# A hybrid decoder layer on eight cores: attention beside the convolutions, half of the merge beside DeltaNet, weight conversion in three stages

## The chip, the cores and the metric

The program runs on the 8 cores of one Trainium2 chip. The batch of 16 sequences is split over them, two sequences of 2048 tokens to a core; every core runs the same program on its own sequences and converts the same weights for itself. The cores exchange nothing. The metric is the device time of the slowest core in microseconds, as a median of several runs.

## The reference

One decoder layer: an adaptive RMSNorm, two token mixers side by side (sliding-window attention and a gated DeltaNet), each projected and gated, then an output projection, then a GeGLU MLP with a short convolution. What the change touches is the mixer:

```python
def hybrid_mixer(h, w_in, ...):
    proj = h @ w_in
    aq, ak, av, dqkv, dz, dbeta, da, gate_a, gate_d = jnp.split(proj, splits, axis=-1)
    y_attn = sliding_window_gqa(aq, ak, av, attn_sinks, rel_bias)     # blocks of 128 queries, this and the previous block's keys
    y_dn = gated_deltanet(dqkv, dbeta, da, dz, dn_conv_w, ...)
    merged = sigmoid(gate_a) * (y_attn @ w_attn_branch) + sigmoid(gate_d) * (y_dn @ w_dn_branch)
    return merged @ w_out

def gated_deltanet(qkv, beta_logits, a_logits, z, conv_w, a_log, dt_bias, norm_w):
    qkv = silu(causal_depthwise_conv(qkv, conv_w))                    # 4 taps
    q, k, v = jnp.split(qkv, 3, axis=-1)
    q, k = l2_normalize(q), l2_normalize(k)
    ...
    o = chunk_gated_delta_rule(q, k, v, g, beta)
    return rms_norm(o, norm_w) * silu(z)
```

## The kernel before

A core goes through 8 tiles of 512 tokens, four for each of its two sequences. Activations lie transposed (channels on partitions, 512 tokens along the row), so that a projection is eight matmuls of 128x512 over the contraction and a drain. All on-chip data lies in one tensor, `arena`, and all accumulators in eight banks `ps`, of which six are handed out in turn by `psum()` and two, `psA`, are kept for attention's output. The kernel records each engine's instructions in the order in which the Python code calls them, and inserts semaphore waits from what each instruction reads and writes; every engine then runs its own list in order. So the order of the code is the order of each queue, and an instruction that waits holds up all behind it on its engine. Since one helper (L140) records every compute instruction, rows of the profile all carry that line; L152 is the helper for DMAs.

A tile goes through these stages:

- the norm and the projections of q, k, v and the two gates of the recurrence;
- the convolution stage (`conv_task`, 12 tasks for q, k and v of 4 heads). One task: 8 matmuls; ACT copies the result times one tap and saves the last 3 columns (Copy, small copy); DVE adds the other taps in 6 SCALAR_TENSOR_TENSOR steps; ACT Silu and Square; a matmul with ones; ACT Ln; ACT Exp; DVE multiply. The v tasks end with the Silu;
- `z`: 32 matmuls and 4 Silus;
- attention (`attn_task`) and DeltaNet (`dn_task`) together. Attention takes a block of 128 queries in four steps: scores, bias (DVE add) and Exp and the product with V for one group of heads, the same for the other group, the division by the denominator (6 small DVE steps), and a transpose with a copy. DeltaNet has a task for each block of 128 tokens in 17 steps; steps 5 to 11 (the levels of a triangular inverse) are 12 matmuls of 128x128 with one ACT copy and two DVE steps. GpSimd (POOL) makes `kw` and `ktl` in step 3; `kw` is first read in step 13;
- the merge: for each of 8 column blocks, 4 matmuls for the branch and 8 for its gate, a Sigmoid and a product, first for attention (`m1`), then for DeltaNet, where POOL adds the two into `mT`: 192 matmuls of 128x512;
- the output projection with its norm, and the MLP.

`run_tasks` interleaves tasks: it goes round all active tasks, oldest first, and lets each do one step; in a round it admits one new task of each class, up to that class's limit. A round of the convolution stage thus holds, in this order, the Exp of one task, the Ln of the next, Silu and Square of the next, and the matmuls, the Copy and the taps of the newest. With four tasks at once, the 12 convolution tasks take 13 rounds. Of DeltaNet's tasks two run at once, so a tile has two pairs, one after the other.

The weights arrive as float32. At the start POOL issues DMAs that convert them to bfloat16 into DRAM buffers (`wsc_q`, ..., 52 DMAs); where two DMAs write one buffer, the second waits for the first. SP then loads a unit of them at a time into four slots, three ahead (`W.acquire`). At the start of each sequence POOL also clears the state and the convolution's halos (`memset`), and in the first sequence these stand behind all 52 DMAs.

Of the kernel before, what the change touches and what calls it, by code (L numbers as in the profile page):

```python
# [47 lines left out]
class Prog:  # L48
# [95 lines left out]
        self._commit(op, rb, wb)  # L144
        return op

    def dma(self, eng, out, in_, key, is_output=False, **kw):
        op = Op()
        op.eng = eng
        op.is_dma = True  # L150
        op.needed = False
        op.fn = lambda e, out=out, in_=in_, kw=kw: e.dma_start(out=out, in_=in_, **kw)  # L152
        rb, wb = self._record(op, [in_], [out])
        c = self.dma_counts.get(key, 0) + 16
        self.dma_counts[key] = c
        op.stream = "dma:" + key
        op.count = c
        self._commit(op, rb, wb)
        if is_output:
            self.out_dma.append((op.stream, c))  # L160
        return op
# [83 lines left out]
def build_program(ntiles=NSEQ * NT, dbg=(), stop=None):  # L245
# [25 lines left out]
    with contextlib.ExitStack() as st:  # L271
# [118 lines left out]
        junk = alloc([D], BF16)  # L390

        units = []

# [31 lines left out]
            add_unit(f"dn{j}", [(lambda u, nfc=nfc: v3(u, nfc, 1024),  # L425
                                 w_dn[4 * j * 128:(4 * j + nfc) * 128, :].rearrange("(fc p) n -> p fc n", p=128))], n=nfc * 1024)
        unit_ap = {name: u for name, u, _ in units}
        for name, u, srcs in units:
            for f, s_ in srcs:
                p.dma("pool", f(u), s_, key="cv_" + name)  # L430

        def load_unit(name):
            def ld(slot, key):
# [68 lines left out]

        ada_vec(0)
        ada_vec(1)

        ov_save = state["off"]
        raug = alloc([8])
# [17 lines left out]
        state["off"] = ov_save  # L525

        OV = state["off"]
        m1 = alloc([KC, T])
        xn = [m1[:, 2 * b:2 * b + 2, :].rearrange("p a t -> p (a t)") for b in range(NB)]
        state["off"] = OV  # L530
        DK_ = 2
        dF = [[alloc([4, 128]) for _ in range(2)] for _ in range(DK_)]
        state["off"] = OV + KC * T * 4
        OV1 = state["off"]
        qT = alloc([4, T], BF16)
        yaT = alloc([4, T], BF16)
# [13 lines left out]
        ends.append(state["off"]); state["off"] = OV2  # L550
        sc_r = Ring([512], F32, 2)
        pT_r = Ring([4, 128], BF16, 4)
        yat_r = Ring([512], BF16, 2)
        DN_NAMES = ["ktok", "vtok", "qd", "AqkT", "A", "Xa", "Xb", "Pa", "Pb", "PTa", "PTb", "TbT", "kw", "ktl", "nwT"]
        Dset = []
        for j in range(DK_):
# [54 lines left out]
        def prenorm_to_uT(xt, wcol, shv, s):  # L611
            ss = small.next()[:, 0:NB]
            for b in range(NB):
                act(junk, xt[:, b, :], AF.Square, accum_out=ss[:, b:b + 1])
            r = rstd_from_ss(ss, NB, 1.0 / D)
            for b in range(NB):
                act(xn[b], xt[:, b, :], AF.Copy, scale=r[:, b:b + 1])
            for kc in range(KC):
                ps = psum()
                for b in range(NB):  # L620
                    tr(ps[:, b * 128:(b + 1) * 128], xn[b][:, kc * 128:(kc + 1) * 128], ident)
                act(uT[:, kc, :], ps[:, :], AF.Identity, bias=modcol(shv)[:, kc, s:s + 1], scale=wcol[:, kc:kc + 1])

        def postnorm_residual(xt, b, phs, gw, ytr):
            ss2 = small.next()[:, 0:2]
            for hf in range(2):
                act(junk[:, 0:512], phs[hf][:, :], AF.Square, accum_out=ss2[:, hf:hf + 1])
# [23 lines left out]
        def stage(name):  # L651
            if stop == name:
                raise _Stop()

        tile_no = 0
        try:
          stage('P')
          for s in range(NSEQ):
# [7 lines left out]
            for ti in range(NT):  # L666
# [44 lines left out]
                def conv_task(ui, hh, dst):  # L711
# [30 lines left out]
                        act(acc, acc, AF.Exp, scale=-0.5, bias=(-0.5 * float(np.log(128.0)) if ui == 0 else 0.0))  # L742
                        tt("dve", dst[:, hh, :], slv, acc, ALU.mult)
                    return gen

                run_tasks([("B", BK_, conv_task(ui, hh, dst)) for ui, dst in enumerate((dqT, dkT, dvT)) for hh in range(4)])
                sl = W.acquire("z")
                wu = v3(sl, 8, 512)
                for hh in range(4):
                    ps = psum()  # L750
                    for kc in range(KC):
                        mm(ps[:, :], wu[:, kc, hh * 128:(hh + 1) * 128], uT[:, kc, :], start=(kc == 0), stop=(kc == KC - 1))
                    act(szT[:, hh, :], ps[:, :], AF.Silu)
                if "dqT" in dbg and tile_no == 0:
                    dbg_dump("dqT", dqT, [128, 4, T])
                    dbg_dump("dkT", dkT, [128, 4, T])
                    dbg_dump("dvT", dvT, [128, 4, T])
                stage('B')

                def attn_task(j):  # L760
                    for b in range(NB):
# [176 lines left out]
                for pas, (wn, gn, srcT) in enumerate((("wa", "ga", yaT), ("wd", "gd", ydT))):  # L938
                    for hf in range(2):
                        wb_ = v3(W.acquire(f"{wn}{hf}"), 4, 512)  # L940
                        wg = v3(W.acquire(f"{gn}{hf}"), 8, 512)
                        for cc in range(4):
                            c = hf * 4 + cc
                            pb_ = psum()
                            for kc in range(4):
                                mm(pb_[:, :], wb_[:, kc, cc * 128:(cc + 1) * 128], srcT[:, kc, :], start=(kc == 0), stop=(kc == 3))
                            pg_ = psum()
                            for kc in range(KC):
                                mm(pg_[:, :], wg[:, kc, cc * 128:(cc + 1) * 128], uT[:, kc, :], start=(kc == 0), stop=(kc == KC - 1))
                            sg = sc_r.next()  # L950
                            act(sg, pg_[:, :], AF.Sigmoid)
                            if pas == 0:
                                tt("dve", m1[:, c, :], pb_[:, :], sg, ALU.mult)
                            else:
                                tt("dve", sg, pb_[:, :], sg, ALU.mult)
                                tt("pool", mT[:, c, :], sg, m1[:, c, :], ALU.add)
# [129 lines left out]
```

How the kernel before makes its waits and increments, by code:

```python
                def body(eng):  # L187
                    waited = {}
                    for o in self.ops[e]:
                        for s, c in o.deps.items():
                            v = c if s.startswith("dma:") else final[(s, c)]
                            if waited.get(s, 0) < v:
                                eng.wait_ge(sems[s], v)
                                waited[s] = v
                        ins = o.fn(eng)
                        if o.is_dma:
                            ins.then_inc(sems[o.stream], 16)
                        elif o.needed:
                            ins.then_inc(sems[e], 1)
                    if e == "sp":
                        for s, c in self.out_dma:
                            if waited.get(s, 0) < c:
                                eng.wait_ge(sems[s], c)
                                waited[s] = c
```

## Time and profile before

| | |
|---|---|
| runs | 4306.56 us median of 3 (4302.0 to 4459.9) |
| profiled execution | 4307.07 us, its slowest core's span 4305.5 us |
| the other cores | 4290.8 to 4301.7 us |
| busy, share of the span | TensorE (PE) 64%, DVE 46%, ACT 42%, POOL 14% |
| mean granted TensorE clock | 0.776 of full speed |
| table loads on ACT | 211, 1.28 us each |

The page gives for each engine the time in which it was busy, and for a stretch of time (windows) the same with the granted clock. No engine is busy all the time, so what counts is, stage by stage, which engine waits for which. The timeline shows instructions in order of time with the idle time of the engine before them and what ended it. Times in the trace are microseconds from the start of the span.

### The profile page before, as it was taken

The page shows a single profiled execution, that of the slowest core. Times are in us where ns is not written, and L with a number is a line of the kernel's source. Part 1 is how long each engine was busy: PE and PEld are TensorE (multiplying, and loading weights), DVE is VectorE, ACT ScalarE, POOL GpSimd, SP SyncE. Part 2 cuts the span into 40 slices and gives each one's busy share as a digit, 9 for nine tenths or more (in the row PEclk, how much of TensorE's full clock was granted, in tenths as well). Part 3 has the DMA queues.
Part 4 walks back from the last instruction along what each step waited for, and adds up shares of the span by engine and source line. Part 5 has one row for each costly group of instructions (what it writes and reads, how often), then busy time and mean ns, then how long its engine had stood idle before and what let it go on. Part 6 is the DMA issues. An engine that isn't in the chain of part 4 may idle for free.

```text
span 4305.5 us, 49076 instructions; the slowest of 8 cores (4290.8 to 4305.5 us)
## 1 busy us (share of the span) xinstructions
PE 2738.2 (64%) x14254; PEld 1480.1 (34%) x14254; DVE 1971.4 (46%) x4012; ACT 1822.7 (42%) x3450; POOL 583.5 (14%) x448
## 2 busy tenths in 40 slices
PE   5203589855776558755776558755776557755775
PEld 5101356423432243223432244323432243223432
DVE  0003633525463463725463463725464463725464
ACT  0104423255353644355353644345353644345352
POOL 1010011100121002200121002200121002200121
PEclk9756577876798768976798768976798758976798
DMA  9978034320122103220122102220122202220132
GB/s 149 149 94 117 1 108 138 122 98 25 69 98 95 72 1 108 103 98 25 67 100 93 74 1 106 99 104 25 50 108 88 88 1 98 106 86 25 50 108 74
DMA packets 124056, 346.75 MB, mean 81 GB/s; under 512 B 16227, under 2 KB 78835, under 8 KB 96148
## 3 DMA queue, kind: packets, MB, share of 16 engines
q1 hardware_dynamic: 75092, 312.14, 20.8%
q0 software_dynamic: 48704, 31.48, 7.3%
q8 instruction: 122, 2.00, 0.2%
q14 instruction: 138, 1.13, 0.1%
HBM read 358.27 MB, written 48.27 MB: 94 GB/s over the span
## 4 chain that ended last, share of the span: by engine, by line
DVE 32%; PE 30%; ACT 16%; issue 12%; DMA 4%; another core or an unknown queue 3%; DVEq 1%; POOL 1%; ACTq 0%; POOLq 0%
DVE arena L140 32%; PE ps L140 30%; ACT arena L140 13%; ACT L140 3%; DMA wsc_up<-w_up 2%; DMA wsc_q<-w_in 1%; DVEq L193 1%; POOL arena L140 1%; DMA wsc_kvg<-w_in 0%; ACTq L193 0%; POOL wsc_up L152 0%; POOL wsc_dn L152 0%; POOLq L176 0%; POOL wsc_wo L152 0%
## 5 line engine op out<-in xcount | busy, mean ns | idle before, releaser
L140 PE MATMUL ps<-arena 128*128 128x512 bf16 (+6 forms) x14254 | 2738.2, 354 | 1541.5 <-ACT arena L140 1015.2
L140 PEld LDWEIGHTS ps<-arena 128*128 128x128 bf16 (+1 forms) x14254 | 1480.1, 131 | 2799.1 <-issue 2034.3
L140 DVE SCALAR_TENSOR_TENSOR arena<-ps,arena 128x510 f32<-128x510 f32 (+4 forms) x1248 | 875.5, 706 | 487.2 <-ACT arena L140 414.5
L140 ACT ACTIVATE arena<-ps 128x512 bf16<-128x512 f32 (+5 forms) x1336 | 579.9, 440 | 1106.8 <-PE ps L140 912.8
L140 POOL TENSOR_TENSOR arena<-arena 128x512 bf16<-128x512 f32 (+2 forms) x368 | 533.2, 1453 | 3312.6 <-ACT arena L140 1533.1
L140 ACT ACTIVATE arena<-arena 128x512 f32<-128x512 f32 (+7 forms) x1135 | 612.6, 567 | 840.2 <-DVE arena L140 808.4
L140 DVE TENSOR_TENSOR arena<-ps,arena 128x512 f32<-128x512 f32 (+5 forms) x746 | 413.9, 574 | 555.2 <-PE ps L140 416.4
L140 ACT ACT_TABLE_LOAD x211 | 270.7, 1283 | 495.7 <-DVE arena L140 444.5
L140 DVE SCALAR_TENSOR_TENSOR arena<-arena 128x2 f32<-128x2 f32 (+4 forms) x1028 | 325.3, 316 | 272.6 <-POOL arena L140 164.0
L140 ACT ACTIVATE arena<-ps,arena 128x512 f32<-128x512 f32 (+1 forms) x576 | 398.9, 699 | 28.7 <-PE ps L140 23.0
L140 DVE TENSOR_TENSOR arena<-arena 128x512 bf16<-128x512 f32 (+5 forms) x236 | 158.2, 670 | 428.5 <-ACT arena L140 426.8
L140 DVE CAST arena<-ps 128x512 bf16<-128x512 f32 x168 | 114.9, 684 | 196.9 <-PE ps L140 196.7
L140 DVE COPY arena<-ps 128x4 f32<-128x4 f32 (+2 forms) x101 | 41.1, 433 | 165.1 <-PE ps L140 123.2
L140 DVE SCALAR_TENSOR_TENSOR arena<-arena,ps 128x128 f32<-128x128 f32 x128 | 44.4, 347 | 80.0 <-PE ps L140 70.0
L140 DVE TENSOR_SCALAR arena<-arena 128x4 f32<-128x4 f32 (+1 forms) x145 | 24.1, 166 | 69.2 <-ACT arena L140 58.6
L140 DVE RECIPROCAL arena<-arena 128x4 f32<-128x4 f32 (+1 forms) x144 | 24.7, 171 | 60.5 <-ACT arena L140 53.6
L152 POOL DMA_DIRECT2D wsc_up<-w_up x22 | 19.9, 946 | 239.2 <-DMA wsc_up<-w_up 230.6
L140 ACT ACTIVATION_READ_ACCUMULATOR arena<-ps 128x1 f32 x128 | 24.9, 194 | 0.0
L140 DVE COPY arena<-arena 128x512 f32<-128x512 f32 (+1 forms) x64 | 21.6, 352 | 5.0 <-PE ps L140 4.1
L140 POOL COPY arena<-arena 128x128 bf16<-128x128 bf16 x16 | 4.7, 291 | 89.7 <-PE ps L140 89.7
L152 POOL DMA_DIRECT2D wsc_q<-w_in x8 | 6.8, 851 | 55.2 <-DMA wsc_q<-w_in 54.3
L140 ACT ACTIVATION_READ_ACCUMULATOR arena<-arena 128x1 f32 x64 | 11.9, 186 | 0.0
(18 smaller groups left out, 28.1 us busy)
## 6 DMA issues: line engine op xcount, KB each, us to landing
arena<-wsc_up SPq DMA_DIRECT2D x88, 1024.0 KB, 4.8
arena<-wsc_dn SPq DMA_DIRECT2D x40, 1024.0 KB, 4.8
arena<-ada_w SPq DMA_DIRECT2D x24, 1024.0 KB, 7.2
arena<-x SPq DMA_DIRECT2D x8, 2048.0 KB, 9.2
arena<-wsc_ga SPq DMA_DIRECT2D x16, 1024.0 KB, 4.8
arena<-wsc_gd SPq DMA_DIRECT2D x16, 1024.0 KB, 7.0
arena<-wsc_wo SPq DMA_DIRECT2D x16, 1024.0 KB, 5.6
out<-arena SPq DMA_DIRECT2D x8, 2048.0 KB, 8.0
```

The lines of the kernel that those rows point to most:

```text
L140: op.fn = lambda e, meth=meth, kw=kw: getattr(e, meth)(**kw)
L152: op.fn = lambda e, out=out, in_=in_, kw=kw: e.dma_start(out=out, in_=in_, **kw)
L193: eng.wait_ge(sems[s], v)
```

## The change

The order of the stages in a tile is changed, and with it the place of some buffers:

- `attn_task` is taken out of the DeltaNet stage and runs in the convolution stage, ahead of the convolution tasks in each round; `z` follows both.
- The attention half of the merge becomes a task (`mergeA_task`, 8 steps of 12 matmuls, a Sigmoid and a product) that runs beside DeltaNet's tasks; the other half stays where it was.
- The conversions of weights are issued in three parts: q to z at the start; the gates, branches and output projection after the second `ada_vec`; the 22 of `w_up` after `z` of the first tile, and the 6 of `w_dn` after its DeltaNet stage. Each part's DMAs wait for the last matmul recorded before them. The clearing of the state now stands ahead of the last two parts on POOL.
- `m1` is held in bfloat16; the throw-away output of the norms goes into buffers that exist anyway; attention's and merge's small buffers get places of their own.

```diff
+    def dma(self, eng, out, in_, key, is_output=False, after=(), **kw):
...
+        for o_ in after:
+            if op.deps.get(o_.stream, 0) < o_.count:
+                op.deps[o_.stream] = o_.count
...
-        for name, u, srcs in units:
-            for f, s_ in srcs:
-                p.dma("pool", f(u), s_, key="cv_" + name)
+        def convert(names, after=()):
+            for name, u, srcs in units:
+                if name in names:
+                    for f, s_ in srcs:
+                        p.dma("pool", f(u), s_, key="cv_" + name, after=after)
+        def last_pe():
+            return [p.ops["pe"][-1]] if p.ops["pe"] else []
+        convert(["q", "kvg", "dq", "dk", "dv", "z"])
...
         ada_vec(1)
+        convert(["wa0", "ga0", "wa1", "ga1", "wd0", "gd0", "wd1", "gd1", "wo0", "wo1"], after=last_pe())
...
-                run_tasks([("B", BK_, conv_task(ui, hh, dst)) for ui, dst in enumerate((dqT, dkT, dvT)) for hh in range(4)])
-                sl = W.acquire("z")
...
-                run_tasks([("C", 1, attn_task)] + [("D", DK_, dn_task(b)) for b in range(NB)])
+                def mergeA_task(j):
+                    for hf in range(2):
+                        wb_ = v3(W.acquire(f"wa{hf}"), 4, 512)
+                        wg = v3(W.acquire(f"ga{hf}"), 8, 512)
+                        for cc in range(4):
+                            c = hf * 4 + cc
+                            pb_ = psum()
+                            for kc in range(4):
+                                mm(pb_[:, :], wb_[:, kc, cc * 128:(cc + 1) * 128], yaT[:, kc, :], start=(kc == 0), stop=(kc == 3))
+                            pg_ = psum()
+                            for kc in range(KC):
+                                mm(pg_[:, :], wg[:, kc, cc * 128:(cc + 1) * 128], uT[:, kc, :], start=(kc == 0), stop=(kc == KC - 1))
+                            sg = sg_r.next()
+                            act(sg, pg_[:, :], AF.Sigmoid)
+                            tt("dve", m1[:, c, :], pb_[:, :], sg, ALU.mult)
+                            yield
+                run_tasks([("C", 1, attn_task)] + [("B", BK_, conv_task(ui, hh, dst)) for ui, dst in enumerate((dqT, dkT, dvT)) for hh in range(4)])
+                sl = W.acquire("z")
...
+                if tile_no == 0:
+                    convert([f"up{j}" for j in range(11)], after=last_pe())
+                run_tasks([("D", DK_, dn_task(b)) for b in range(NB)] + [("E", 1, mergeA_task)])
+                if tile_no == 0:
+                    convert([f"dn{j}" for j in range(6)], after=last_pe())
```

Three places show how the instructions stand. The first is ACT in the convolution stage, one round: before, the Exp of one task, the Ln of the next, Silu, Square, Copy and the small copy. (`s_dve` and the like are the semaphores of the engine waited for.)

```order
L140 ACTIVATE arena<-arena 128x512
L140 ACTIVATE arena<-ps 128x512 [waits s_pe]
L140 ACTIVATE arena<-arena 128x512 [waits s_dve]
L140 ACTIVATE arena<-arena 128x512 [waits s_act]
L140 ACTIVATE arena<-ps,arena 128x512 [waits s_pe]
L140 ACTIVATE arena<-ps 128x3 [waits s_act]
```

The same place in the changed kernel, a round in which attention has scores:

```order
L140 ACTIVATE arena<-arena 128x512 [waits s_dve] x2
L140 ACTIVATE arena<-arena 128x512
L140 ACTIVATE arena<-ps 128x512 [waits s_pe]
L140 ACTIVATE arena<-arena 128x512
L140 ACTIVATE arena<-arena 128x512 [waits s_act]
L140 ACTIVATE arena<-ps,arena 128x512 [waits s_pe]
L140 ACTIVATE arena<-ps 128x3 [waits s_act]
```

Attention's two Exps now stand ahead of the round's Exp and Ln, and each of the two waits for a DVE add; on DVE these adds stand behind the taps of the round before.

The second place is PE in a round of DeltaNet's levels with merge's new task, in the changed kernel: one task's three products, merge's branch and gate, and the first two products of the other task.

```order
L140 MATMUL ps0<-arena 128x128 x4
L140 MATMUL ps1<-arena 128x128 x4
L140 MATMUL ps2<-arena 128x128 x4
L140 MATMUL ps3<-arena 128x512 x4
L140 MATMUL ps4<-arena 128x512 x8
L140 MATMUL ps5<-arena 128x128 x4
L140 MATMUL ps0<-arena 128x128 x4
```

Before, such a round of the first pair held attention's scores (two of 128x512) and its products with V in that place; 12 matmuls of 128x512 stand there now.

The third is POOL's list at the start, before:

```order
L152 DMA wsc_wo<-w_o 1024x1x512 x2
L152 DMA wsc_up<-w_up 1024x1x256 x22
L152 DMA wsc_dn<-w_dn 512x1x1024 x5
L152 DMA wsc_dn<-w_dn 128x2x1024
L140 MEMSET arena 128x512 x2
L140 MEMSET arena 128x36
L140 MEMSET arena 128x88
L140 TENSOR_TENSOR arena<-arena 128x512 x4
```

and in the changed kernel:

```order
L152 DMA wsc_wo<-w_o 1024x1x512 x2
L140 MEMSET arena 128x512 x2
L140 MEMSET arena 128x36
L140 MEMSET arena 128x88
L140 COPY arena<-arena 128x128
L140 COPY arena<-arena 128x2x64
L152 DMA wsc_up<-w_up 1024x1x256 x22
L140 TENSOR_TENSOR arena<-arena 128x512 x8
L152 DMA wsc_dn<-w_dn 512x1x1024 x5
L152 DMA wsc_dn<-w_dn 128x2x1024
```

The clearing moved ahead of `w_up`'s 22 DMAs, and these now stand between attention's last copies and the `kw` and `ktl` (TENSOR_TENSOR) of the first tile's DeltaNet.

## Rows read from the trace of the kernel before

**Rows 1.** The page's chain of work that ended last, by engine.

```profile
DVE 32%; PE 30%; ACT 16%; issue 12%; DMA 4%; another core or an unknown queue 3%; DVEq 1%; POOL 1%; ACTq 0%; POOLq 0%
```

**Rows 2.** Windows, fourth tile; length, busy PE, PEld, DVE, ACT, POOL, clock, DMA, GB/s.

```profile
1895.00:1974.00 79.00, 40.39 (x122) 14.46 (x122) 39.83 (x82) 54.32 (x78) 0.00 (x0) 0.75 0.13 45
...
1980.00:2054.00 74.00, 41.40 (x330) 29.68 (x328) 44.92 (x101) 32.06 (x68) 5.55 (x6) 0.59 0.00 1
2054.00:2106.00 52.00, 30.01 (x249) 23.43 (x250) 35.00 (x70) 23.74 (x54) 4.97 (x4) 0.60 0.00 1
2106.00:2149.00 43.00, 43.00 (x195) 19.23 (x194) 12.79 (x19) 11.68 (x19) 8.85 (x7) 0.97 0.37 129
```

**Rows 3.** Timeline, one round of the convolution stage, fourth tile.

```profile
1906.50 1.28 ACT L140 ACT_TABLE_LOAD   x1 [1.70 <-DVE arena L140]
1907.80 1.35 ACT L140 ACTIVATE arena<-arena 128x512 f32<-128x512 f32 x2
1909.05 0.67 ACT L140 ACTIVATE arena<-ps,arena 128x512 f32<-128x512 f32 x1
...
1909.29 3.16 PE L140 MATMUL ps<-arena 128*128 128x512 bf16 x9 [3.10 <-ACT arena L140]
...
1910.00 1.28 ACT L140 ACT_TABLE_LOAD   x1
1910.09 0.75 DVE L140 SCALAR_TENSOR_TENSOR arena<-ps,arena 128x509 f32<-128x509 f32 x1 [3.67 <-ACT arena L140]
...
1911.83 0.58 ACT L140 ACTIVATE arena<-ps 128x512 f32<-128x512 f32 x1
...
1913.59 1.28 ACT L140 ACT_TABLE_LOAD   x1 [1.18 <-DVE arena L140]
```

**Rows 4.** Timeline, same tile: attention's first adds, DeltaNet's first matmuls, two of attention's Exps.

```profile
1973.94 1.29 DVE L140 TENSOR_TENSOR arena<-ps,arena 128x512 f32<-128x512 f32 x2
...
1979.30 2.69 PE L140 MATMUL ps<-arena 128*128 128x65 bf16 x19 [0.30 <-ACT arena L140]
...
1982.66 1.23 ACT L140 ACTIVATE arena<-arena 128x512 bf16<-128x512 f32 x2 [0.38 <-DVE arena L140]
```

**Rows 5.** Groups, the fourth tile: ACT's table loads.

```profile
L140 ACT ACT_TABLE_LOAD x26 | 33.4, 1283 | 22.7 <-DVE arena L140 18.0 <-PE ps L140 4.6
```

**Rows 6.** Timeline of the DeltaNet stage: POOL's `kw` and `ktl` of each pair's first task.

```profile
1988.10 2.48 POOL L140 TENSOR_TENSOR arena<-arena 128x512 bf16<-128x512 bf16 x2 [119.92 <-ACT arena L140]
...
2062.69 2.48 POOL L140 TENSOR_TENSOR arena<-arena 128x512 bf16<-128x512 bf16 x2 [51.40 <-PE ps L140]
```

**Rows 7.** Timeline, DVE in two levels of the second pair, one task's cast in each.

```profile
2083.57 0.68 DVE L140 CAST arena<-ps 128x512 bf16<-128x512 f32 x1
...
2085.96 0.68 DVE L140 CAST arena<-ps 128x512 bf16<-128x512 f32 x1
```

**Rows 8.** Timeline, PE in the merge of that tile.

```profile
2104.97 44.88 PE L140 MATMUL ps<-arena 128*128 128x512 bf16 x200 [3.16 <-ACT arena L140]
```

**Rows 9.** Timeline of the start: POOL's conversions and clearing, ACT's and DVE's first convolution.

```profile
257.45 1.70 POOL L152 DMA_DIRECT2D wsc_up<-w_up  x2 [11.41 <-DMA wsc_up<-w_up]
...
350.83 0.83 POOL L152 DMA_DIRECT2D wsc_up<-w_up  x1 [8.18 <-DMA wsc_up<-w_up]
...
355.30 1.88 POOL L140 MEMSET arena<- 128x512 f32 x4
...
191.48 0.69 ACT L140 ACTIVATE arena<-ps,arena 128x512 f32<-128x512 f32 x1
...
357.24 0.22 DVE L140 SCALAR_TENSOR_TENSOR arena<-arena 128x3 f32<-128x3 f32 x1 [163.96 <-POOL arena L140]
```

**Rows 10.** DMA issues up to 400 us: the conversion of `z`.

```profile
wsc_z<-w_in POOLq DMA_DIRECT2D x1, 1024.0 KB, 51.3
```

**Rows 11.** Windows of the first tile: its merge, and the `ada_vec` behind it.

```profile
565.00:609.00 44.00, 44.00 (x201) 20.00 (x199) 13.42 (x20) 11.92 (x19) 8.85 (x7) 0.96 0.37 122
609.00:632.00 23.00, 22.18 (x123) 22.09 (x122) 1.13 (x4) 0.15 (x1) 1.26 (x1) 0.59 0.67 224
```

More of the change, by code:

```diff
@@ L145, in I @@
         return op
-    def dma(self, eng, out, in_, key, is_output=False, **kw):
+    def dma(self, eng, out, in_, key, is_output=False, after=(), **kw):
         op = Op()
@@ L389, in build_program @@
         small = Ring([64], F32, 12)
-        junk = alloc([D], BF16)
         units = []
@@ L527, in build_program @@
         OV = state["off"]
-        m1 = alloc([KC, T])
-        xn = [m1[:, 2 * b:2 * b + 2, :].rearrange("p a t -> p (a t)") for b in range(NB)]
-        state["off"] = OV
+        r0 = alloc([4096])
+        xn = [r0[:, b * 1024:(b + 1) * 1024] for b in range(NB)]
         DK_ = 2
-        dF = [[alloc([4, 128]) for _ in range(2)] for _ in range(DK_)]
-        state["off"] = OV + KC * T * 4
+        dF = [[r0[:, (2 * j + i) * 512:(2 * j + i + 1) * 512].rearrange("p (h i) -> p h i", h=4) for i in range(2)] for j in range(DK_)]
+        m1 = r0[:, 2048:4096].bitcast(BF16).rearrange("p (c t) -> p c t", c=KC)
+        junkF = r0[:, 0:256].bitcast(BF16)
         OV1 = state["off"]
@@ L549, in build_program @@
         Bset = [dict(acc=alloc([T]), sl=alloc([T]), sqb=alloc([T], BF16)) for _ in range(BK_)]
-        ends.append(state["off"]); state["off"] = OV2
         sc_r = Ring([512], F32, 2)
@@ L553, in build_program @@
         yat_r = Ring([512], BF16, 2)
+        ends.append(state["off"]); state["off"] = OV2
+        sg_r = Ring([512], F32, 2)
         DN_NAMES = ["ktok", "vtok", "qd", "AqkT", "A", "Xa", "Xb", "Pa", "Pb", "PTa", "PTb", "TbT", "kw", "ktl", "nwT"]
@@ L613, in prenorm_to_uT @@
             for b in range(NB):
-                act(junk, xt[:, b, :], AF.Square, accum_out=ss[:, b:b + 1])
+                act(xn[b][:, 0:512].bitcast(BF16), xt[:, b, :], AF.Square, accum_out=ss[:, b:b + 1])
             r = rstd_from_ss(ss, NB, 1.0 / D)
@@ L626, in postnorm_residual @@
             for hf in range(2):
-                act(junk[:, 0:512], phs[hf][:, :], AF.Square, accum_out=ss2[:, hf:hf + 1])
+                act(junkF, phs[hf][:, :], AF.Square, accum_out=ss2[:, hf:hf + 1])
             ss = small.next()[:, 0:1]
@@ L744, in conv_task @@
                     return gen
-                run_tasks([("B", BK_, conv_task(ui, hh, dst)) for ui, dst in enumerate((dqT, dkT, dvT)) for hh in range(4)])
-                sl = W.acquire("z")
[L748 to L758, printed above, removed]
                 def attn_task(j):
@@ L930, in dn_task @@
                     return gen
-                run_tasks([("C", 1, attn_task)] + [("D", DK_, dn_task(b)) for b in range(NB)])
+                def mergeA_task(j):
[16 more added lines that the diff above has]
+                sl = W.acquire("z")
+                wu = v3(sl, 8, 512)
+                for hh in range(4):
+                    ps = psum()
+                    for kc in range(KC):
+                        mm(ps[:, :], wu[:, kc, hh * 128:(hh + 1) * 128], uT[:, kc, :], start=(kc == 0), stop=(kc == KC - 1))
+                    act(szT[:, hh, :], ps[:, :], AF.Silu)
+                if tile_no == 0:
+                    convert([f"up{j}" for j in range(11)], after=last_pe())
+                stage('B')
+                run_tasks([("D", DK_, dn_task(b)) for b in range(NB)] + [("E", 1, mergeA_task)])
+                if tile_no == 0:
+                    convert([f"dn{j}" for j in range(6)], after=last_pe())
                 if "yaT" in dbg and tile_no <= 1:
@@ L937, in build_program @@
                 stage('D')
[L938 to L956, printed above, removed]
+                for hf in range(2):
+                    wb_ = v3(W.acquire(f"wd{hf}"), 4, 512)
+                    wg = v3(W.acquire(f"gd{hf}"), 8, 512)
+                    for cc in range(4):
+                        c = hf * 4 + cc
+                        pb_ = psum()
+                        for kc in range(4):
+                            mm(pb_[:, :], wb_[:, kc, cc * 128:(cc + 1) * 128], ydT[:, kc, :], start=(kc == 0), stop=(kc == 3))
+                        pg_ = psum()
+                        for kc in range(KC):
+                            mm(pg_[:, :], wg[:, kc, cc * 128:(cc + 1) * 128], uT[:, kc, :], start=(kc == 0), stop=(kc == KC - 1))
+                        sg = sg_r.next()
+                        act(sg, pg_[:, :], AF.Sigmoid)
+                        tt("dve", sg, pb_[:, :], sg, ALU.mult)
+                        tt("pool", mT[:, c, :], sg, m1[:, c, :], ALU.add)
                 if "mT" in dbg and tile_no == 0:
```

## The prediction

> **What bounds the kernel now.** I read the chain of waits first [rows 1]: DVE, PE and ACT share it at 32, 30 and 16%, so no engine is the bound and each stage has to be read by itself. Then windows, stage by stage, of a tile in the middle [rows 2]: the engines' busy times there fall short of the stretch everywhere but in the merge (43.0 of 43 us on PE). So a stage before the merge lasts as long as its waits. The timeline shows which.
>
> A round of the convolution stage is a loop between ACT and DVE [rows 3]. From one Silu's table load (1906.50) to the next (1913.59) it takes 7.09 us: load 1.28, Silu and Square 1.35, Copy 0.67, small copy and hand-over 0.4, then DVE's six taps from 1910.09 to about 1913.5. Under the taps, ACT does the other load, Exp and Ln (done at 1912.4): they cost nothing. Of PE's 9 matmuls (3.16 us) nothing shows. The stage takes 79 us, and DeltaNet's first matmuls come at about 1979.7 [rows 4], 85 us after its start.
>
> Of DeltaNet's pairs the first has attention beside it, the second has nothing. `kw` of the first starts at 1988.1, of the second at 2062.7 [rows 6]: the first pair takes 74.6 us. The second starts 8 us ahead of its `kw`, at 2054.5, and ends with the merge's start, at 2105.6 [rows 2, 8]: 51 us. In its levels a round takes 2.39 us [rows 7], filled by DVE.
>
> The merge is PE alone, 0.224 us for a matmul (44.88 for 200) [rows 8].
>
> **The change, per tile.** *Attention into the convolutions.* Its two Exps of a round wait for two DVE adds that stand behind the taps. So ACT's group of Exp and Ln, hidden under the taps now, starts only when the taps are done. Counted from the taps' end in such a round: 0.1 + half of the two adds' 1.29 [rows 4], load 1.28 and two Exps 1.23 [rows 3, 4] give 3.4. Then the 8 products with V (19 matmuls of that stretch took 2.69 [rows 4], so 8 take 1.1) to 4.5, the matmul with ones 0.35 (3.16 over 9), and only behind these the newest task's 8 matmuls, 2.8 to 3.4, to about 8.3. On ACT the Ln can end at 5.6, then load 1.28 and Silu with Square 1.35 end at 8.3 too. Copy and hand-over 1.1 bring the taps to 9.4, and their 3.4 to 12.9: 5.8 us more than 7.09. Four rounds are of this kind (rounds 4, 5, 8, 9): 23. Round 0 has the same chain ahead of its Copy without the load: 7. Round 1 needs no load for its Exps, since Ln and Exp come without one between them now: 4. Rounds with attention's division (6 small DVE steps, some 2 us) or its transpose have room beside ACT's 3.3 and cost nothing; without that cover they would cost 2 each.
>
> At the end, two more rounds of scores, the division, the transposes and `z` follow each other: from the last taps, 3.4 for the first Exps, 5 for the second scores, adds, load and Exps, 1.1 for the products, 1.5 for the division and transposes, and `z`'s 32 matmuls at 0.224 with some at the lower clock, 8.6: 19.6. Now it is 5.7, because `z` runs beside the last taps. That is 14 more. Together +48; with the Ln's wait and half of the tail hidden it would be +38, with all matmuls at 0.4 us +54.
>
> *Attention out of DeltaNet:* the first pair becomes like the second, 74.6 to 51, -23.6.
>
> *Half of the merge beside DeltaNet.* The stage after loses 96 matmuls at 0.224: -21.5. What the new task costs in the first pair no row shows. Below, it is nothing: PE is busy 30 of 52 us in a pair [rows 2], and 21.5 would fit. Above, it is 30: in each of 8 rounds 12 matmuls at twice 0.224, 5.4, less the 1.7 of idle PE. I take it by order. In the levels PE gets 12 x 0.224 = 2.7 between the two tasks' products, and DVE's product for merge waits for its Sigmoid with the other task's steps behind it, so a round goes from 2.39 to about 5: +2.6 in three rounds, 8. In the first five rounds the Sigmoids alternate on ACT with DeltaNet's Exps, 10 more table loads of 1.28 [rows 5], on a path that is serial through ACT and DVE: 12. Together +20, range 12 to 30.
>
> So +48 - 23.6 + 20 - 21.5 = +23 for a tile, and for the seven tiles after the first +161. Which loads come is countable: each change of function set in ACT's order, 26 a tile now [rows 5], 40 then, 211 to 323 in all. `m1` in bfloat16 changes no row that waits, since the stage that reads it is PE's.
>
> *A rule against it.* The row: after a table load of 1.28 the next ACTIVATE starts 0.02 us later [rows 3]. The Trainium skill (ScalarE: Activation LUTs, "What ACT_TABLE_LOAD costs" and the rule behind "Table sets: the hidden batching unit") says to batch calls by set, since a switch costs a drain of about 1.38 us besides the load. By the row, 14 more loads a tile are at most 18 us of ACT; by the rule 37 us, so the sum would be 19 us a tile higher. The trace shows no such gap.
>
> **The start.** Now the first convolution's taps wait for the clearing behind all conversions: ACT's first Copy is at 191.5, the second tap at 357.2 [rows 9]. The weights are there earlier: `z`, last of its group, is converted 51 us after its issue at 84 [rows 10]. In the changed kernel the stage starts at 191.5 and, with a tile's 85 + 48 and 3 less because the first block has one key block, DeltaNet starts at 321. There POOL issues `w_up`'s 22 DMAs, of which every second waits for the one before: from 257.45 to 350.83 are nine of eleven such pairs [rows 9], 10.4 each, so 114 in all, to 435. Behind them are `kw` and `ktl`; the first pair needs `kw` in its 13th step, some 45 us after its start, and stands from 366 to 435. This is the new wait in the first tile. Then 15 for the rest of the pair, 51 for the second, 22 for half a merge: 523 against 609 now [rows 11], -86. `w_dn`'s conversions then run beside the `ada_vec` loads, which use 0.67 of the DMA engines already [rows 11]: I give back 15, ends 0 and 31. So -71, ends -86 and -55. If the stand at `kw` had cover, the gain would be 65 higher.
>
> **Sum.** Against the profiled execution's own 4307.07 (span 4305.5; the median of runs, 4306.56, is the same within 0.6): 4307 + 161 - 71 = **4397**, 2.1% slower. With all low ends 4307 + 7 x (38 - 23.6 + 12 - 21.5) - 86 = 4255; with all high ends 4307 + 7 x (54 - 23.6 + 30 - 21.5) - 55 = 4524.
>
> **The rivals.** (A) The merge's matmuls fill idle PE for nothing. For it: PE's 30 of 52 us, and a granted clock of 0.60 there that more work may raise. Against it: levels filled by DVE [rows 7], and Sigmoids between Exps. 20 a tile less from seven tiles: 4257, no measurable change. (B) Not slower at all: attention's Exps hide under the taps as Exp and Ln do now, and only the two adds (1.3) and half of the tail show, +17 instead of +48. For it: ACT is busy 54 of 79 us, DVE 40. Against it: the adds stand behind the taps on DVE. It decides from where attention's place costs less than 35 a tile: there the seven tiles only eat the start's gain. 4397 - 7 x 31 = 4180. (C) The start gives nothing, because `w_up`'s DMAs, now issued when the tile also loads weights, hold POOL some 70 us longer than 114: 4468. (D) The rule on tables holds where sets alternate outside the rows seen so far: 19 in eight tiles, 4549.
>
> **How the numbers follow.** Forecast 0.58, A 0.14, B 0.10, C 0.13, D 0.05. Two per cent, about what a measurement of this kernel can tell from no change, is 86 us: slower from 4393, faster below 4220. The forecast lies at that line, so its chance splits, 0.30 slower and 0.28 the same. Slower: 0.30 + C + D = 0.48. Faster: B and a little of A, 0.11. The same: 0.41. The range leaves out D and most of B: 4250 to 4510, which are about the ends of the unknown costs.
>
> **What would show it.** In a middle tile: convolution rounds of 12 to 13 us where attention has scores, with ACT idle on DVE ahead of an Exp's load; about 133 us from the stage's start to DeltaNet's first matmul; a first pair of about 71 and a second of 51; a merge of 22; 323 loads. In the first tile: taps from 192 on, POOL in `w_up`'s DMAs until about 435, PE idle ahead of the 13th step. I am wrong if attention's Exp rounds stay near 7 us, if the first pair with merge stays near 51, or if the first tile does not win some 70 us.

## The result, and the profile after

The changed kernel takes 4472.47 us (median of 10 runs, 4458.42 to 4575.94), the kernel before 4307.73 us (10 runs): a ratio of 1.0373, 95% interval 1.0353 to 1.0393. It is slower by 3.7%; 2.1% was forecast. Medians include executions that were slowed on one die and ratios leave them out, so the two need not agree; every ratio below is against runs of the kernel before on the same chip.

The profiled execution took 4459.74 us, 152.7 more than that of before. The start of each tile, taken as ACT's first prenorm step, divides this. The first tile ends at 861.4 (before 893.3): -31.9. The seven others take 3596.7 against 3412.2: +184.5, or 26.4 each. The forecast was -71 and +161.

Page of after: the engines' busy times (the span is 4458.1 us) and the chain of waits by engine.

```profile
PE 2769.3 (62%) x14254; PEld 1446.0 (32%) x14254; DVE 1973.1 (44%) x4012; ACT 1968.2 (44%) x3562; POOL 579.0 (13%) x448
...
PE 32%; DVE 31%; ACT 16%; issue 12%; DMA 7%; DVEq 1%; POOL 1%; ACTq 0%; POOLq 0%; SPq 0%
```

The chain looks much as before [rows 1], with DMA at 7% instead of 4. PE, DVE and POOL are busy within 1.2% as long as before; ACT has 112 more table loads, 144 us. The rest of the added time is waiting. The stages show where.

Windows of after's fourth tile (columns as in rows 2): convolutions with attention; their tail with `z`; DeltaNet's first pair with the half merge; the second pair; the rest of the merge. Then POOL's `kw` and `ktl` of each pair's first task (against rows 6).

```profile
1914.00:2023.00 109.00, 47.87 (x176) 17.25 (x176) 51.18 (x110) 63.51 (x93) 0.99 (x2) 0.68 0.07 27
2023.00:2043.00 20.00, 12.37 (x63) 5.58 (x63) 4.57 (x12) 10.64 (x14) 0.00 (x0) 0.63 0.00 1
2043.00:2115.00 72.00, 48.14 (x338) 27.92 (x336) 36.24 (x72) 40.73 (x70) 4.97 (x4) 0.80 0.19 59
2115.00:2166.00 51.00, 28.95 (x247) 23.27 (x245) 34.64 (x70) 23.06 (x53) 4.97 (x4) 0.63 0.00 1
2166.00:2192.00 26.00, 23.13 (x95) 9.94 (x96) 7.35 (x11) 6.44 (x10) 7.38 (x7) 0.84 0.24 82
```

```profile
2050.85 2.48 POOL L140 TENSOR_TENSOR arena<-arena 128x512 bf16<-128x512 bf16 x2 [84.37 <-ACT arena L140]
...
2123.19 2.48 POOL L140 TENSOR_TENSOR arena<-arena 128x512 bf16<-128x512 bf16 x2 [57.09 <-PE ps L140]
```

From the stage's start to DeltaNet's first matmul (2042.5) it is 128.5 us, where it was 85 [rows 2, 4]. In the first window ACT is busy 63.5 of 109 us and DVE 51.2: the stage got longer by waiting. From `kw` to `kw` the first pair takes 72.3 us (before 74.6), where about 71 was forecast, and the second pair about 51, as forecast. DeltaNet as a whole takes 123.2 us (before 125.9), and from its last matmul to the merge's end it is 26.7 (before 42.7).

Timeline of after, one round of the convolution stage with attention's scores (against rows 3).

```profile
1949.85 1.28 DVE L140 TENSOR_TENSOR arena<-ps,arena 128x512 f32<-128x512 f32 x2
1950.61 1.28 ACT L140 ACT_TABLE_LOAD   x1 [4.21 <-DVE arena L140]
1951.90 1.67 ACT L140 ACTIVATE arena<-arena 128x512 bf16<-128x512 f32 x3
...
1953.19 4.15 PE L140 MATMUL ps<-arena 128*128 128x65 bf16 x18 [0.30 <-ACT arena L140]
...
1954.26 0.60 ACT L140 ACTIVATE arena<-ps 128x512 f32<-128x512 f32 x1 [0.69 <-PE ps L140]
...
1954.88 1.28 ACT L140 ACT_TABLE_LOAD   x1
...
1956.17 1.35 ACT L140 ACTIVATE arena<-arena 128x512 f32<-128x512 f32 x2
...
1957.43 0.67 ACT L140 ACTIVATE arena<-ps,arena 128x512 f32<-128x512 f32 x1
...
1958.46 0.75 DVE L140 SCALAR_TENSOR_TENSOR arena<-ps,arena 128x509 f32<-128x509 f32 x1 [4.10 <-ACT arena L140]
...
1962.57 1.28 ACT L140 ACT_TABLE_LOAD   x1 [4.21 <-DVE arena L140]
```

This is the loop of the prediction. ACT stands 4.21 us until the first add behind the taps is done, then runs load, Exps, Ln, load, Silu with Square and Copy; DVE stands 4.10 us until the Copy. The two engines work one after the other: 11.96 us from load to load, where it was 7.09 and 12.9 was forecast.

The same timeline, PE at the tail of the stage.

```profile
2026.50 0.21 PE L140 MATMUL ps<-arena 128*128 128x65 bf16 x1 [8.10 <-ACT arena L140]
...
2031.05 0.22 PE L140 MATMUL ps<-arena 128*128 128x65 bf16 x1 [2.52 <-ACT arena L140]
...
2033.33 12.93 PE L140 MATMUL ps<-arena 128*128 128x128 bf16 x59 [1.01 <-DVE arena L140]
```

The last two products with V come one after the other, each behind its Exps, and only then `z` (the last row mixes it with DeltaNet's first). From the last tap (2023.8) to `z`'s last matmul (2042.7) it is 18.9 us; 19.6 was forecast.

Groups of after, ACT's table loads, of the whole run and of the fourth tile alone.

```profile
L140 ACT ACT_TABLE_LOAD x323 | 414.4, 1283 | 389.2 <-DVE arena L140 259.3 <-PE ps L140 113.4 <-DMA arena<-cT 13.9
...
L140 ACT ACT_TABLE_LOAD x40 | 51.3, 1283 | 46.6 <-DVE arena L140 32.3 <-PE ps L140 14.0
```

Timeline of after, ACT in the first pair: Sigmoids of the half merge (from `ps`, 0.60) alternate with DeltaNet's small steps, a load ahead of each.

```profile
2044.51 1.28 ACT L140 ACT_TABLE_LOAD   x1 [0.62 <-DVE arena L140]
2045.80 0.21 ACT L140 ACTIVATE arena<-arena 128x4 f32<-128x4 f32 x1
2046.02 1.28 ACT L140 ACT_TABLE_LOAD   x1
2047.31 0.60 ACT L140 ACTIVATE arena<-ps 128x512 f32<-128x512 f32 x1
2047.93 1.28 ACT L140 ACT_TABLE_LOAD   x1
```

Timeline of after, PE at the start of the remaining merge.

```profile
2168.87 6.30 PE L140 MATMUL ps<-arena 128*128 128x512 bf16 x16 [3.21 <-DVE arena L140]
```

Before, PE went from DeltaNet into the merge without a stop [rows 8], since the attention half was ready. That half is gone now, and PE waits 3.21 us for DeltaNet's output.

Timelines of the first tile of after: POOL's first and last conversion of `w_up` and the `kw` behind them; then PE at `ada_vec`, behind the merge.

```profile
322.83 0.83 POOL L152 DMA_DIRECT2D wsc_up<-w_up  x1 [77.47 <-PE ps L140]
...
447.00 0.83 POOL L152 DMA_DIRECT2D wsc_up<-w_up  x1 [8.31 <-DMA wsc_up<-w_up]
447.77 4.11 POOL L140 TENSOR_TENSOR arena<-arena 128x512 bf16<-128x512 bf16 x4
...
561.92 6.96 PE L140 MATMUL ps<-arena 128*128 128x2 f32 x32 [21.80 <-DMA arena<-ada_w]
579.17 20.61 PE L140 MATMUL ps<-arena 128*128 128x2 f32 x96 [10.29 <-DMA arena<-ada_w]
```

POOL stands in `w_up` for 125 us (114 was forecast), and DeltaNet's `kw` behind it. After the merge (540.1) PE waits 21.80 and 10.29 us for the `ada` loads, which share the DMA engines with `w_dn`'s conversions; the output projection starts at 604.3, 64.2 us after the merge. Before it was 27.4 (608.5 to 635.9; windows in rows 11).

### The profile page after: what moved, and what is told of

The parts are those of the page before. It is cut to its first block, busy times and chain, and to the rows that moved or that the text cites. A ratio compares the mean times of both kernels' runs of the same rounds, so it can differ in the third digit from the quotient of the medians.

```text
span 4458.1 us, 48961 instructions; the slowest of 8 cores (4446.0 to 4458.1 us)
## 1 busy us (share of the span) xinstructions
PE 2769.3 (62%) x14254; PEld 1446.0 (32%) x14254; DVE 1973.1 (44%) x4012; ACT 1968.2 (44%) x3562; POOL 579.0 (13%) x448
## 4 chain that ended last, share of the span: by engine, by line
PE 32%; DVE 31%; ACT 16%; issue 12%; DMA 7%; DVEq 1%; POOL 1%; ACTq 0%; POOLq 0%; SPq 0%
PE ps L140 32%; DVE arena L140 31%; ACT arena L140 13%; ACT L140 4%; DMA wsc_up<-w_up 2%; DMA wsc_q<-w_in 1%; DVEq L196 1%; DMA arena<-ada_w 1%; DMA arena<-escr 1%; DMA wsc_kvg<-w_in 1%; POOL arena L140 1%; ACTq L196 0%; DMA arena<-selc 0%; DMA escr<-arena 0%; POOL wsc_up L152 0%
## 5 line engine op out<-in xcount | busy, mean ns | idle before, releaser
L140 PE MATMUL ps<-arena 128*128 128x512 bf16 (+5 forms) x14254 | 2769.3, 353 | 1662.7 <-ACT arena L140 934.5
L140 PEld LDWEIGHTS ps<-arena 128*128 128x128 bf16 (+1 forms) x14254 | 1446.0, 128 | 2985.6 <-issue 2274.8
L140 DVE TENSOR_TENSOR arena<-ps,arena 128x512 bf16<-128x512 f32 (+5 forms) x746 | 413.9, 574 | 620.3 <-PE ps L140 319.2
```

The costliest lines, as they stand in the source:

```text
L140: op.fn = lambda e, meth=meth, kw=kw: getattr(e, meth)(**kw)
```

## The experiments

**Each part alone.** First, staged conversions in the kernel before:

```diff
 # kernel before, with convert() and last_pe() of the change
+        convert(["q", "kvg", "dq", "dk", "dv", "z"])
...
+                    convert([f"up{j}" for j in range(11)], after=last_pe())
...
+                    convert([f"dn{j}" for j in range(6)], after=last_pe())
```

> The kernel before with the staged weight conversions alone: attention stays beside DeltaNet's first pair and the merge stays whole. Theory: staging is a gain that stands by itself. The first convolution no longer waits for the clearing (taps from about 192 instead of 357), but POOL's w_up transfers hold the first pair's kw, so about 60 us are left: 4247 (4235 to 4265), and tiles 1 to 7 last 484.8 us as before. Rival: staging gives nothing, because what is won at the start is given back to the ada loads behind w_dn: 4300 to 4310. The prediction's own price, -71, would be 4236.

Measured: 4240.49 us, ratio 0.9797 (0.9746 to 0.9847). The first tile ends at 818.9, 74 earlier; the fourth lasts 485.2. That this is near the prediction's -71 is chance, since the -71 counted the longer convolution stage in front of `w_up`. Here the merge ends 101 us earlier than before (507.7 against 608.5), and 27 are given back behind it: PE waits 21.98 us for the `ada` loads in this kernel too. Timeline of this kernel, POOL at the end of `w_up`:

```profile
386.31 0.83 POOL L152 DMA_DIRECT2D wsc_up<-w_up  x1 [8.47 <-DMA wsc_up<-w_up]
387.07 4.11 POOL L140 TENSOR_TENSOR arena<-arena 128x512 bf16<-128x512 bf16 x4
```

`kw` comes 61 us earlier than in the changed kernel: `w_up` is issued behind `z`, and `z` comes at 272.5 here and at 322.8 there, behind the longer convolution stage; the other 10 are slower transfers. My estimate of -60 was too small.

Second, attention's place alone (all conversions are issued at the start again, which the lines below leave out):

```diff
 # changed kernel
-                run_tasks([("D", DK_, dn_task(b)) for b in range(NB)] + [("E", 1, mergeA_task)])
+                run_tasks([("D", DK_, dn_task(b)) for b in range(NB)])
...
+                for _ in mergeA_task(0):
+                    pass
```

> The changed kernel without its other two parts: all conversions are issued at the start again, and the attention half of the merge runs straight ahead of the other half; only attention's place (beside the convolutions) is left of the change. Theory: attention's place alone costs +43 in the convolution stage and gives back 23 in DeltaNet's first pair, +19 a tile in eight tiles: 4460 (4430 to 4480). Rival, the half merge beside DeltaNet is what makes the kernel slow: then this one is at 4307 or below. Rival, both share the cost: about 4380.

Measured: 4443.36 us, ratio 1.0266 (1.0197 to 1.0335); the fourth tile lasts 501.6, 17 more than before. Windows of that tile (convolutions with `z`, DeltaNet, merge), and the group of table loads:

```profile
1949.00:2078.00 129.00, 61.13 (x235) 22.81 (x236) 55.46 (x120) 74.06 (x106) 0.99 (x2) 0.65 0.06 23
2078.00:2176.00 98.00, 53.62 (x491) 41.83 (x489) 64.79 (x132) 46.07 (x104) 9.94 (x8) 0.67 0.04 12
2176.00:2219.00 43.00, 43.00 (x194) 19.21 (x193) 13.61 (x20) 11.65 (x19) 7.71 (x7) 0.97 0.40 126
```

```profile
L140 ACT ACT_TABLE_LOAD x243 | 311.8, 1283 | 313.3 <-DVE arena L140 241.4 <-PE ps L140 60.1 <-DMA arena<-cT 9.9
```

The stage takes 129 us without merge task or staging, so attention's place is the cause of that. It adds 32 loads to 211, 4 a tile: 5.1 us of ACT for a stage that is 43 longer. DeltaNet alone takes 98.6 from its first matmul to its last, so attention's leaving gives 27.3.

Third, the half merge alone, beside the second pair:

```diff
 # kernel before, with mergeA_task of the change
-                run_tasks([("C", 1, attn_task)] + [("D", DK_, dn_task(b)) for b in range(NB)])
+                run_tasks([("C", 1, attn_task), ("C", 1, mergeA_task)] + [("D", DK_, dn_task(b)) for b in range(NB)])
```

To fit, `m1`, its sigmoids and the norms' throw-away output are held as in the changed kernel or in bfloat16.

> The kernel before with the half merge alone moved: attention stays beside DeltaNet's first pair, and the attention half of the merge follows it there as a task, mostly beside the second pair; conversions all at the start. Theory: what the merge stage loses (16 us, not the 21.5 of its matmuls, since the tail of DeltaNet is uncovered) and what DeltaNet's pair pays for it (about 20) nearly cancel: +4 a tile, 4340 (4300 to 4380). Rival, the half merge is what makes the kernel slow: +20 a tile or more, 4470. Rival A of the prediction, it fills idle PE for nothing: -16 to -21 a tile, 4140 to 4180.

Measured: 4368.78 us, ratio 1.0076 (1.0051 to 1.0101), about 4340 against the 4307 above; the fourth tile lasts 487.6, +2.8. DeltaNet goes from 125.9 to 146.0, the stretch behind it from 42.7 to 26.7. The two nearly cancel, as expected. The merge is not what makes the change slow, nor is it free.

**The order in ACT's queue.** Attention's task is pipelined by one round: scores, then the Exps and products of the round before, then the adds. The edit does more than that, in lines left out below: each head group's division follows a round after its products, its block's transposes a round after that, and scores stand in eight rounds running. So attention ends in 11 rounds, where it took 16, three more than the convolutions' 13.

```diff
 # changed kernel, attn_task; seq_ is the list of (block, head group)
+                    for k in range(len(seq_) + 3):
...
+                        if 0 <= k - 1 < len(seq_):
+                            b1, kv1 = seq_[k - 1]
+                            pts = {}
+                            for kb, sc in scs[k - 1].items():
...
+                                tt("dve", sc, pss_[kb][:, :], biasT[kb][:, 4 * kv:4 * kv + 4, :], ALU.add)
+                                scs[k][kb] = sc
```

> The changed kernel with one difference: attention's task beside the convolutions issues a round's Exps and products with V one round after the scores and adds that they need, so that no Exp stands in ACT's queue behind an add that stands behind the same round's taps. Number of Exps, adds and table sets per round as in the changed kernel. Theory (queue order): the group of Exp and Ln is hidden under the taps again, rounds fall from 12 to about 8 us, convolution stage to DeltaNet's first matmul about 92 us instead of 128.5, so -36 a tile: 4180 (4150 to 4230). Rival (the added table loads or PE's extra matmuls make the rounds long, whatever the order): loads stay near 320, rounds stay near 12 us, 4440 to 4475.

Measured: 4201.14 us, ratio 0.9599 (0.9535 to 0.9664), about 4134 against the 4307 above: 7.5% below the changed kernel by the ratios. Timeline of this kernel, ACT in one round with attention's Exps:

```profile
1836.83 1.28 ACT L140 ACT_TABLE_LOAD   x1
1838.12 1.35 ACT L140 ACTIVATE arena<-arena 128x512 f32<-128x512 f32 x2
1839.38 0.67 ACT L140 ACTIVATE arena<-ps,arena 128x512 f32<-128x512 f32 x1
...
1840.34 1.28 ACT L140 ACT_TABLE_LOAD   x1
1841.63 1.67 ACT L140 ACTIVATE arena<-arena 128x512 bf16<-128x512 f32 x3
1843.87 0.60 ACT L140 ACTIVATE arena<-ps 128x512 f32<-128x512 f32 x1 [0.56 <-PE ps L140]
1844.48 1.28 ACT L140 ACT_TABLE_LOAD   x1
```

The second load comes right behind the Copy with nothing waited for, and the three Exps (two of attention's) run while DVE does the taps, which start at 1840.42. The round is 7.65 us; the eight rounds with Exps are 7.5 to 8.8. Windows of the tile: convolutions with attention and `z`; DeltaNet; merge.

```profile
1807.00:1891.00 84.00, 52.97 (x218) 21.10 (x219) 52.08 (x115) 65.85 (x98) 0.58 (x2) 0.74 0.09 29
1891.00:2022.00 131.00, 81.65 (x592) 53.11 (x589) 73.26 (x146) 66.03 (x128) 9.94 (x8) 0.71 0.10 33
2022.00:2049.00 27.00, 23.79 (x98) 10.13 (x98) 8.09 (x12) 6.88 (x11) 7.74 (x7) 0.84 0.22 78
```

All of attention lies in a stage of 84 us, as long as it was without attention. PE's matmuls are the same, so they did not make the rounds long.

By ACT's small copies (one for each convolution task), of the 44 us that went 6 lay ahead of the first copy, 16 between the first and the twelfth, and 22 behind it, where two of attention's score rounds had been left over. The first two parts fit the order in the queue: ACT no longer waits for an add ahead of Exps, as it did for 4.21 us. The third is mostly the packing into 11 rounds, which leaves no score round behind the taps. That split is read from the two traces; no run has the later Exps without the packing.

The loads are 291, 4 a tile fewer, so my expectation that their number stays was off; 5.1 us of loads cannot be the 44 that went. By counting and not by a run of its own, the loads had that small part. DeltaNet with the half merge takes 131 here, not 123; its first 4 us lie beside the last taps. So the tile wins 36.5 (474.2 against 510.7), not 44: the 36 that were expected, but split otherwise.

**The half merge's loads.**

```diff
 # changed kernel, mergeA_task
-                            act(sg, pg_[:, :], AF.Sigmoid)
+                            act(sg, pg_[:, :], AF.Copy)
```

> The changed kernel with a Copy where the task of the half merge has its Sigmoid: attention's gate is multiplied without its sigmoid, so this part of the computation is left out. Copy needs no table of its own, so Sigmoid's loads beside DeltaNet (10 a tile) go; PE's matmuls and DVE's products stay. Prediction's term: those loads cost 12 a tile in the first pair, 4376 (4360 to 4390). Rival, PE's extra matmuls and DVE's queue alone make the pair with the merge 20 us longer: 4465 to 4475 with DeltaNet's stage still at 123.

Measured: 4396.74 us, ratio 1.0174 (1.0114 to 1.0234), about 4382 against the 4307 above, 243 loads; the fourth tile lasts 498.4 where the changed kernel has 510.7. Window of its DeltaNet stage:

```profile
2017.00:2128.00 111.00, 71.18 (x590) 48.59 (x588) 70.26 (x140) 50.36 (x112) 9.94 (x8) 0.81 0.11 39
```

111 us, between 98 without the task and 123 with it: the ten loads cost 12.3, as the prediction had it. The other 12.3 stay with the loads gone, where 8 were forecast; that they are PE's and DVE's queues is the prediction's reading, and no run takes them apart.

**The start in the changed kernel.** `w_dn` issued later:

```diff
 # changed kernel, first tile; now behind the second prenorm
-                    convert([f"dn{j}" for j in range(6)], after=last_pe())
...
+                if tile_no == 0:
+                    convert([f"dn{j}" for j in range(6)], after=last_pe())
```

> The changed kernel with w_dn's conversions issued behind the first tile's second prenorm, not behind its DeltaNet. Theory: w_dn's transfers, issued at 518, hold the ada loads that the first tile's w_o waits for; without them the 64 us from the merge's end to w_o shrink to about the 27 of the kernel before: 25 to 37 less, 4435 to 4447. Rival: the sum of bytes has to pass in the first tile anyway, and the later ada loads wait for w_dn then: 4465 to 4475.

Measured: 4432.79 us, ratio 1.0264 (1.0206 to 1.0322). Window of this kernel, from the merge's end to the output projection:

```profile
550.00:579.00 29.00, 27.86 (x146) 27.74 (x145) 2.58 (x11) 1.20 (x2) 1.15 (x1) 0.56 0.64 215
```

29 us instead of 64, so `w_dn` was what the `ada` loads waited for. On this core (1) the first tile ends only 13.6 earlier: its merge ends 10 later, behind a slower `w_up`, and the two projections behind the `ada` loads take 12 longer. The other cores of the same execution show that this does not belong to the edit. `kw` comes at 440.0 to 456.2 over the eight cores (441.9 to 449.3 in the changed kernel). From POOL's last addition of the merge to the tile's end six of them take 280 to 283 us and cores 0 and 1 295 to 297, where the changed kernel's cores take 312 to 320. The first tile ends at 829 us in the median of the cores, where the changed kernel has 859: the edit is worth about 30, within the 25 to 37 expected.

`w_up` in two rows of halves:

```diff
 # changed kernel, convert(), for w_up only
+                for h_ in range(2):
+                    for name, u, srcs in units:
+                        if name in names:
+                            p.dma("pool", srcs[h_][0](u), srcs[h_][1], key="cv_" + name, after=after)
```

> The changed kernel with w_up's 22 transfers in another order: the first halves of all eleven units, then the second halves, so that POOL does not stand at every second one until the one before has landed. Bytes, number and place in the program are the same. Theory: POOL is through in a third of its 125 us, the first pair's kw has no wait, DeltaNet of the first tile ends about 65 earlier: 4407 (4395 to 4425). Rival: POOL's issue is paced by the transfers themselves, not by the wait of a half for the other: 4465 to 4475.

Measured: 4441.73 us, ratio 1.0289 (1.0198 to 1.038); the first tile ends at 810.1, 51 earlier. Timeline, POOL, the first halves and the last second half; then the window of the whole:

```profile
319.99 9.46 POOL L152 DMA_DIRECT2D wsc_up<-w_up  x11 [76.27 <-PE ps L140]
333.46 0.83 POOL L152 DMA_DIRECT2D wsc_up<-w_up  x1 [4.01 <-DMA wsc_up<-w_up]
...
397.15 0.83 POOL L152 DMA_DIRECT2D wsc_up<-w_up  x1 [4.00 <-DMA wsc_up<-w_up]
```

```profile
320.00:398.00 78.00, 40.49 (x279) 22.63 (x281) 31.73 (x62) 33.54 (x59) 18.65 (x23) 0.79 1.08 137
```

POOL is through in 78 us instead of 125, not in a third: eleven first halves are issued in 9.46 us, but each second half still waits 4 to 10 us for its first half to land. So both theories hold in part; in the first tile 51 of the 65 came. Over the whole run, cores 0 to 3 take 4396 to 4408 us, and cores 4 to 7 4407 to 4426, where the changed kernel's cores take 4446 to 4458.

**All that helped, together.** Later Exps, the half merge straight ahead of the other half, and both edits of the start.

> Attention's Exps a round later, no half merge beside DeltaNet (it runs straight ahead of the other half), w_dn's conversions behind the second prenorm and w_up's transfers in halves. From the 4145 of the version with later Exps: 5 to 9 a tile less for the merge, -65 for w_up, -25 for w_dn: 4000 (3950 to 4070). Rival, the start's two edits give nothing: 4075 to 4105; rival, the merge half beside DeltaNet is worth its place now that attention's tail is gone: above 4100.

Measured: 4000.84 us (7 runs), ratio 0.9256 (0.922 to 0.9293), 7.4% faster than the kernel before. Windows of the fourth tile (convolutions with attention and `z`, DeltaNet, merge; DeltaNet's first matmul, at 1775.1, lies in the first window):

```profile
1694.00:1782.00 88.00, 54.37 (x226) 21.29 (x230) 54.62 (x121) 67.25 (x101) 0.58 (x2) 0.74 0.11 37
1782.00:1884.00 102.00, 59.91 (x490) 46.31 (x493) 67.70 (x134) 47.24 (x106) 9.94 (x8) 0.60 0.01 1
1884.00:1926.00 42.00, 40.83 (x187) 18.39 (x188) 11.07 (x16) 10.84 (x17) 8.85 (x8) 1.00 0.45 150
```

The tile lasts 460.9, 13.3 less than with the half merge beside DeltaNet; over the seven later tiles it is 9.7 each (3254.4 against 3322.3). The first tile ends at 737.1, where 893.3 was.

## Why the prediction was right or wrong

The direction and the main mechanisms were right; the sum was 62.7 us short (4397 against 4459.7). Two terms were mis-sized: the start, by 39, and the tile, by 3.4 in each of seven. The tile came that near partly by luck, as its four terms show.

**Attention into the convolutions, +48.** Measured +43.5 (128.5 against 85). By the small copies, 6 of it lie ahead of the first copy, 24 in the rounds and 13 in the tail, where 7, 27 and 14 were forecast. Rounds with scores are 11.8 to 12.2, not 12.9; the tail is 18.9, not 19.6. The reason for the rounds, Exps behind adds behind taps, is seen in ACT's wait of 4.21 us, and with a round between adds and Exps the same rounds are 7.5 to 8.8. That version takes the tail away too, but by packing attention into 11 rounds.

**Attention out of DeltaNet, -23.6.** Measured -27.3 (125.9 to 98.6): from `kw` to `kw` the first pair without attention takes 50.7, where 51 was forecast. The other 3.4 are its opening, from DeltaNet's first matmul to the first `kw`: 5.0 us in the version with attention's place alone, 8.4 before. The step left this out.

**Half of the merge beside DeltaNet, +20.** Measured +24.6 (98.6 to 123.2); 12.3 of it the loads, as forecast; the rest was put at 8 and is 12.3.

**The merge stage, -21.5.** Measured -16.0. The step counted matmuls alone and missed that the moved half had covered the end of DeltaNet; the other half needs `ydT` and waits 3.21.

The four measured terms make +24.8, the tile's own length +25.9 (510.7 against 484.8). The prediction's +23 was near because its errors have both signs, which is luck: attention's two terms came out 8.2 better than forecast, the half merge's two 10.1 worse. The half merge's place was given as a gain of 1.5 and cost 8.6.

**The start, -71.** This is the step that failed most: -31.9. DeltaNet starts at 322.1 (321 forecast). `w_up`'s pairs take 11.4 instead of 10.4, so `kw` comes at 447.8 instead of 435 and DeltaNet ends 12.1 later than forecast. The uncovered tail makes the merge's end 5.0 later again. And "I give back 15, ends 0 and 31" was 36.8, outside both ends: the wait for the `ada` loads, which the version with `w_dn` later takes away. 12.1 + 5.0 + 21.8 = 38.9. A first tile that does not win some 70 us was one of the prediction's own signs of being wrong, and it came.

**The loads.** 323 forecast, 323 measured.

**The rivals.** A (the half merge is free) falls: +24.6. B (the Exps hide) falls for this kernel at 43.5 a tile, above its decisive 35; the version with later Exps makes it true, with a stage of 84 us and about 4134, where B gave 4180. C (the start gives nothing) was half true: 32 were left, but by a slower `w_up` of 11 us and not of 70, and the `ada` loads. D falls. After a load of 1.28 at 2046.02 the next ACTIVATE starts at 2047.31, 0.01 us behind it, and so it is after all 323 loads. The Trainium skill (ScalarE: Activation LUTs, "What ACT_TABLE_LOAD costs") gives a drain of about 1.38 us with a switch; the trace after has no such gap in the places where sets alternate, so its advice to batch by set ("Table sets: the hidden batching unit") holds here for the 1.28 us and for the wait in which a load stands, not for a drain.

## What to carry to other kernels

Where engines run their lists in order, moving a task beside another is worth what its first wait allows: ask which instruction of the host task stands ahead of the one that it waits for. Here one round of distance between the adds and their Exps, with attention packed so that no score round is left behind the taps, turned a loss of 3.7% into a gain of 4%. And work that fills an engine's idle time may also be the cover of somebody's tail; when it is moved, count what it covered.

## What the runs showed that was not expected

- The half merge raised the granted clock of the pair that it stands beside (means between the two levels, 1.2 and 2.4 GHz, as shares of full speed), and the pair was longer all the same. The first pair has 0.80 and 72 us in the changed kernel, 0.74 and 47 us in the version with attention's place alone. The second pair has 0.85 and 68 us with the half merge beside it (third experiment), where it had 0.60 and 52 us [rows 2].
- Its price depends on the pair: as a mean of the seven later tiles 4.4 us a tile beside the second pair (3443.1 against 3412.2), 9.9 beside the first in the changed kernel (3596.7 against 3527.7), 9.7 there with the Exps later. In all three it adds ten loads a tile, so their number does not explain the difference; why it is cheaper beside the second pair stays open.
- The same 22 converting DMAs took 125 us with half of them waiting for the one just before, and 78 in two rows of halves, 66 in the last kernel. The mean share of the DMA engines was 1.08 in the 78 us and 0.86 in the 125. A share over 1 can't be read as time in which they were busy, so it is likely but not shown that the wait left them idle part of the time.
